# Dilated attention and retention layer on 8 cores: branch sums taken in as each branch leaves PSUM, squares for the softmax bound on another engine

## What was changed

Two parts. The branch sums are carried along: when a block of dilation 1 leaves PSUM, DVE adds the rows of dilation 16 (loaded from OB[1] by residue, four DMAs) instead of copying, and stores the sum to OB[0]; a block of dilation 4 then loads only OB[0], with one DMA, and DVE adds that. POOL's addition of the two is gone. SP issues the loads three blocks ahead, into a ring of four buffers; the first three are issued together behind block 15, once all stores of dilation 16 have landed. The other part moves the squares of the projection stage from POOL to DVE, at the same place in the order of work.

```diff
--- before.py
+++ after.py
@@ -296,7 +296,7 @@
     g_st = [ay.get(512, BF16) for _ in range(2)]
     o_st = [ay.get(512, F32) for _ in range(2)]
     xown = [ay.get(1024, BF16).rearrange("p (c t) -> p c t", c=8) for _ in range(3)]
-    ob_in = [[ay.get(VROW, F32) for _ in range(2)] for _ in range(2)]
+    ob_in = [ay.get(VROW, F32) for _ in range(4)]
     rden = [ay.get(8, F32) for _ in range(2)]
     att_st = [ay.get(512, BF16) for _ in range(2)]
 
@@ -773,6 +773,21 @@
         ins.then_inc(s_S, 1)
 
     def dve_first(e, own):
+        def squares(u):
+            what, g = u
+            for c in range(4):
+                m = 4 * norm_no[u] + c
+                e.wait_ge(s_eva, act_after[what, g, c])
+                if m >= 4:
+                    e.wait_ge(s_nmm, m - 3)
+                dst = sqb[c]
+                if what == "kT":
+                    src = KT[:, c, g * 512:(g + 1) * 512]
+                else:
+                    src = QT[:, c, :, (g - 4) * 128:(g - 3) * 128]
+                    dst = dst.rearrange("p (r a) -> p r a", r=4)
+                e.tensor_tensor(out=dst, in0=src, in1=src, op=ALU.mult).then_inc(s_sqd, 1)
+
         own.up(e.memset(onesf, 1.0))
         own.up(e.memset(S_f, 0.0))
         own.up(e.memset(S_b, 0.0))
@@ -784,6 +799,8 @@
                 dve_read(e, x)
             elif what == "state":
                 dve_state(e, x)
+            elif what == "squares":
+                squares(x)
             elif what == "norm":
                 i = norm_no[x]
                 e.wait_ge(s_nmm, 4 * (i + 1))
@@ -861,21 +878,6 @@
                 e.wait_ge(s_pj, place["vr", far_at[k - 4]] + 1)
             e.dma_start(out=xfar[k % 4].rearrange("p c t -> p (c t)"), in_=xt[tiles[far_at[k]][1]]).then_inc(s_xfar[k % 4], 16)
 
-        def squares(u):
-            what, g = u
-            for c in range(4):
-                m = 4 * norm_no[u] + c
-                e.wait_ge(s_eva, act_after[what, g, c])
-                if m >= 4:
-                    e.wait_ge(s_nmm, m - 3)
-                dst = sqb[c]
-                if what == "kT":
-                    src = KT[:, c, g * 512:(g + 1) * 512]
-                else:
-                    src = QT[:, c, :, (g - 4) * 128:(g - 3) * 128]
-                    dst = dst.rearrange("p (r a) -> p r a", r=4)
-                e.tensor_tensor(out=dst, in0=src, in1=src, op=ALU.mult).then_inc(s_sqd, 1)
-
         for q in range(4):
             load_cols(1, q)
             load_x(q)
@@ -900,8 +902,6 @@
             elif what == "load_x":
                 for k in x:
                     load_x(k)
-            elif what == "squares":
-                squares(x)
             elif what == "taps":
                 b = x
                 if b == 0:
@@ -1119,6 +1120,11 @@
     def ob_stored(n):
 
         return 16 * min(n, 8) + 64 * max(n - 8, 0)
+
+    def ob_landed(n):
+
+        k = n // 4 + 1
+        return 64 * min(k, 4) + 16 * max(k - 4, 0)
     NV = len(vt)
 
 
@@ -1154,8 +1160,7 @@
     s_pv = sem("att_values")
     s_od = sem("att_out_read")
     s_obw = [sem("branch_out_stored%d" % i) for i in range(2)]
-    s_obi = [sem("branch_out_in%d" % i) for i in range(2)]
-    s_obs = sem("branches_summed")
+    s_obi = [sem("branch_out_in%d" % i) for i in range(4)]
     s_rd = sem("denominators_inverted")
     s_at1 = sem("att_normed")
     s_attw = [sem("att_stored%d" % i) for i in range(2)]
@@ -1187,15 +1192,26 @@
                     e.dma_start(out=residue_rows(OB[0], base - 2048, r), in_=ob_st[b % 2][32 * r:32 * r + 32, :]).then_inc(s_obw[b % 2], 16)
             elif b > 32:
                 att_out(b - 33)
-            m = b - 30
-            if 0 <= m < 16:
-                if m % 4 == 0:
-                    for i in range(2):
-                        e.wait_ge(s_obw[i], ob_stored(10 + 2 * (m // 4)))
-                if m >= 2:
-                    e.wait_ge(s_od, 32 + m - 1)
+            for n in ((0, 1, 2) if b == 15 else (b - 13,)):
+                if b >= 15 and n < 32:
+                    sums_in(n)
+
+        def sums_in(n):
+
+            _, dil, base, _, _ = blocks[16 + n]
+            if n < 16:
                 for i in range(2):
-                    e.dma_start(out=ob_in[m % 2][i], in_=v_rows(OB[i], blocks[32 + m][2] - 2048, 4)).then_inc(s_obi[m % 2], 16)
+                    e.wait_ge(s_obw[i], ob_stored(8))
+            else:
+                for i in range(2):
+                    e.wait_ge(s_obw[i], ob_stored(10 + 2 * ((n - 16) // 4)))
+            if n >= 4:
+                e.wait_ge(s_od, 16 + n - 3)
+            if dil == 1:
+                for r in range(4):
+                    e.dma_start(out=ob_in[n % 4][32 * r:32 * r + 32, :], in_=residue_rows(OB[1], base - 2048, r)).then_inc(s_obi[n % 4], 16)
+            else:
+                e.dma_start(out=ob_in[n % 4], in_=v_rows(OB[0], base - 2048, 4)).then_inc(s_obi[n % 4], 16)
 
         values_in(1)
         e.dma_start(out=dmt, in_=c_dmt).then_inc(s_const2, 16)
@@ -1350,23 +1366,21 @@
 
     def dve_second(e):
         def out(b):
-            bi = blocks[b][0]
             o = pp[1].rearrange("p (two x) -> p two x", two=2)[:, :, 0:260]
             dst = ob_st[b % 2].rearrange("p (two x) -> p two x", two=2)
             e.wait_ge(s_pv, 2 * b + 2)
-            if b < 32:
-                if b >= 2:
-                    e.wait_ge(s_obw[b % 2], ob_stored(b // 2))
+            n, m = b - 16, b - 32
+            if 2 <= b < 34:
+                e.wait_ge(s_obw[b % 2], ob_stored(b // 2))
+            elif m >= 2:
+                e.wait_ge(s_at1, m - 1)
+            if n < 0:
                 e.tensor_copy(out=dst, in_=o).then_inc(s_od, 1)
             else:
-                m = b - 32
-                e.wait_ge(s_obs, m + 1)
-                if m < 2:
-                    e.wait_ge(s_obw[b % 2], ob_stored(16))
-                else:
-                    e.wait_ge(s_at1, m - 1)
-                e.tensor_tensor(out=dst, in0=ob_in[m % 2][0].rearrange("p (two x) -> p two x", two=2), in1=o,
+                e.wait_ge(s_obi[n % 4], ob_landed(n))
+                e.tensor_tensor(out=dst, in0=ob_in[n % 4].rearrange("p (two x) -> p two x", two=2), in1=o,
                                 op=ALU.add).then_inc(s_od, 1)
+            if m >= 0:
                 e.wait_ge(s_od, b + 1)
                 e.reciprocal(out=rden[m % 2], in_=ob_st[b % 2].rearrange("p (h d) -> p h d", h=8)[:, :, 64]).then_inc(s_rd, 1)
 
@@ -1432,10 +1446,6 @@
                 pool_combine(e, ("kr", P_OWN + i - 1))
             if r == 4 and own(i):
                 pool_combine(e, ("qr", P_OWN + i))
-            if H >= 64 and H % 2 == 0 and H < NH:
-                m = H // 2 - 32
-                e.wait_ge(s_obi[m % 2], 32 * (m // 2 + 1))
-                e.tensor_tensor(out=ob_in[m % 2][0], in0=ob_in[m % 2][0], in1=ob_in[m % 2][1], op=ALU.add).then_inc(s_obs, 1)
             if H >= 66 and H % 2 == 0:
                 n = H // 2 - 33
                 e.wait_ge(s_rd, n + 1)
@@ -1453,8 +1463,8 @@
     s_wup = [sem("wup_in%d" % i) for i in range(4)]
     s_lnp = sem("ln_params_in")
 
-    s_ot, s_at, s_xf = s_attw, s_olw, s_obw + s_obi
-    OT0, AT0, XF0 = 128, 128, (ob_stored(16), ob_stored(16), 256, 256)
+    s_ot, s_at, s_xf = s_attw, s_olw, s_obw + s_obi[0:2]
+    OT0, AT0, XF0 = 128, 128, (ob_stored(16), ob_stored(16), ob_landed(28), ob_landed(29))
     s_gt = [sem("gate_in%d" % i) for i in range(2)]
     s_gvar = sem("group_var")
     s_gsd = sem("group_sd")
```

## The program it belongs to

```python
DILATIONS = ((128, 1), (512, 4), (2048, 16))
...
def mix_dilations(branches):
    lse = jnp.stack([b[1] for b in branches], axis=-1)
    w = jax.nn.softmax(lse, axis=-1)
    return sum(w[..., i, None] * o for i, (o, _) in enumerate(branches))
...
        q_a, k_a, v_a, q_r, k_r, v_r, g_r = in_projection(hp, w_in[l])
        o_att = mix_dilations([dilated_branch_prompt(q_a, k_a, v_a, w, d, rel_bias) for w, d in DILATIONS])
        o_ret, st_p = retention_prompt(rotary(q_r, pos_p), rotary(k_r, pos_p) * DK_RET ** -0.5,
                                       v_r.astype(F32))
        y_ret = retention_output(o_ret, g_r)
```

## The kernel as it stood

| | us |
|---|---|
| median of 3 runs | 1312.72 (1304.49 to 1320.94) |
| profiled execution, its own time | 1305.73 |
| its span, the slowest core | 1304.2 (cores 1288.2 to 1304.2) |

### One profiled run, no edit

One profiled execution on the slowest core, in us unless ns is written; L12 is line 12 of the kernel. 1 busy time (PEld: TensorE's weight loads), 2 busy tenths in 40 slices (PEclk: granted clock), 3 DMA queues, 4 the chain that ended last, 5 costly groups with the idle time before them and its releaser, 6 DMA issues.

```text
span 1304.2 us, 22599 instructions; the slowest of 8 cores (1288.2 to 1304.2 us)
## 1 busy us (share of the span) xinstructions
PE 1072.6 (82%) x6998; PEld 542.7 (42%) x6998; DVE 563.0 (43%) x1394; ACT 369.9 (28%) x567; POOL 583.2 (45%) x704
## 2 busy tenths in 40 slices
PE   2687889999339999887534299998999899989995
PEld 1344546434215555544411144444444444444442
DVE  0132324223646788887647500486027702760022
ACT  0122222322004656665512223021321132213200
POOL 5374756553003344357611166232763277326722
PEclk9798999999669999999566699998999999999998
DMA  9889854875235667565579978122872178106401
GB/s 149 129 125 156 150 107 89 184 185 139 80 79 151 162 154 163 125 182 151 178 190 196 226 129 139 42 82 81 138 137 97 66 138 152 56 32 121 84 33 49
DMA packets 98587, 163.89 MB, mean 126 GB/s; under 512 B 11836, under 2 KB 54076, under 8 KB 97448
## 3 DMA queue, kind: packets, MB, share of 16 engines
q0 software_dynamic: 31952, 74.24, 35.4%
q1 hardware_dynamic: 64208, 79.79, 21.5%
q10 hardware_dynamic: 2312, 8.41, 1.6%
HBM read 196.74 MB, written 39.88 MB: 181 GB/s over the span
## 4 chain that ended last, share of the span: by engine, by line
PE 67%; DMA 10%; DVE 9%; issue 5%; POOL 4%; ACT 3%; SPq 1%; POOLq 1%; DVEq 0%; ACTq 0%
PE pp L1605 18%; PE pp L1632 17%; PE pp L571 13%; PE pp L547 5%; PE pp L1578 4%; DMA arenaZ<-GS 2%; DMA arenaX<-w_in 2%; PE pp L1244 2%; ACT arenaX L1321 1%; DMA arenaY<-c_cs 1%; PE pp L1621 1%; DMA vp<-arenaY 1%; DVE arenaX L1378 1%; POOL arenaX L849 1%; POOL gT L877 1%
## 5 line engine op out<-in xcount | busy, mean ns | idle before, releaser
L571 PE MATMUL pp<-arenaX,arenaY 128*128 128x512 bf16 (+2 forms) x1080 | 255.2, 384 | 17.8 <-DMA arenaX<-w_in 10.3
L1605 PE MATMUL pp<-arenaY 128*128 128x512 bf16 x1024 | 234.4, 388 | 13.1 <-ACT arenaY L1688 13.1
L1632 PE MATMUL pp<-arenaX,arenaY 128*128 128x512 bf16 x1024 | 223.1, 379 | 2.2 <-POOL arenaY L1856 2.2
L1856 POOL TENSOR_TENSOR arenaY<-arenaY 128x512 bf16<-128x512 f32 x128 | 132.7, 1037 | 99.9 <-ACT arenaY L1705 99.8
L571 PEld LDWEIGHTS pp<-arenaX,arenaY 128*128 128x128 bf16 x1080 | 100.9, 101 | 136.7 <-issue 47.4
L1605 PEld LDWEIGHTS pp<-arenaY 128*128 128x128 bf16 x1024 | 99.3, 99 | 132.1 <-issue 23.8
L1632 PEld LDWEIGHTS pp<-arenaX,arenaY 128*128 128x128 bf16 x1024 | 99.6, 98 | 121.2 <-issue 3.1
L1321 ACT ACTIVATE arenaX<-pp,negm 128x1024 bf16<-128x1024 f32 x96 | 107.1, 1116 | 135.4 <-PE pp L1244 125.2
L835 POOL TENSOR_TENSOR arenaY<-arenaY 128x256 bf16<-128x256 f32 (+4 forms) x76 | 47.1, 620 | 200.4 <-DVE arenaY L752 200.1
L1705 ACT ACTIVATE arenaY<-pp 128x512 f32<-128x512 f32 x128 | 76.4, 597 | 163.7 <-PE pp L1605 123.4
L1378 DVE TENSOR_TENSOR arenaX<-arenaX,arenaY 128x1024 bf16<-128x1024 bf16 x96 | 86.1, 897 | 57.2 <-ACT arenaX L1321 53.7
(11 more groups left out here) (195 smaller groups left out, 1492.0 us busy)
## 6 DMA issues: line engine op xcount, KB each, us to landing
arenaY<-w_up POOLq DMA_DIRECT2D x64, 512.0 KB, 5.8
arenaY<-xt POOLq DMA_DIRECT2D x49, 256.0 KB, 7.0
arenaX<-VV SPq DMA_DIRECT2D x69, 130.0 KB, 3.5
arenaY<-OB SPq DMA_DIRECT2D x32, 260.0 KB, 3.1
arenaX<-w_down POOLq DMA_DIRECT2D x8, 1024.0 KB, 16.0
arenaX<-w_in POOLq DMA_DIRECT2D x28, 256.0 KB, 16.5
arenaX<-xt POOLq DMA_DIRECT2D x26, 256.0 KB, 6.2
arenaZ<-xo SPq DMA_DIRECT2D x11, 512.0 KB, 4.1
```

The source lines that it names most:

```text
L571: ins = e.matmul(out[:, c0:512], lhsT=x_t[:, c, :], rhs=wj[j][:, c, c0:512], start=c == 0, stop=c == 7)
L1605: ins = e.matmul(ps[use % 4], lhsT=wup[rk % 4][:, k % 2, c, :], rhs=x1T[:, c, :], start=c == 0, stop=c == 7)
L1632: ins = e.matmul(ps[use % 4], lhsT=hT[:, c, t * 128:(t + 1) * 128], rhs=wdn[:, c, half * 512:(half + 1) * 512], start=c == 0, stop=c == 31)
L1856: e.tensor_tensor(out=hT[:, k, :], in0=relu_t[hk % 2], in1=relu_t[hk % 2], op=ALU.mult).then_inc(s_hT, 1)
```

## On the chip

Faster: a run takes 0.94% less time than it did.

| | before | after |
|---|---|---|
| median | 1313.29 us (13 runs) | 1301.73 us (13 runs) |
| ratio to before | | 0.9906 (95% interval 0.9882 to 0.993) |
| span of the profiled execution, slowest core | 1304.2 us | 1300.4 us |
| the same, mean of the 8 cores | 1297.0 us | 1291.2 us |

The kernel is 0.94% faster, about 12 us (1313.3 x 0.0094).

The account below looks back on a forecast made before the run. The prediction took PE as nearly full in both stages, with time lost where it waits for a chain through POOL. Squares 8 us and branch sums 7 us gave 15 us less, 1298 us, range 1281 to 1311.

Parts of the forecast that it names:

- 8 from the squares: Projection stage: POOL's four squares leave the chain of waits at three places, 3 us each, less 1 or 2 us.
- 7 from the branch sums: Attention stage: 9 us at the start of dilation 4, 1 or 2 in the last blocks, less 3 to 4 at block 16.
- other waits: Projection stage: waits that may take back 1 or 2 us of the 9 us won by moving the squares.
- The gain at dilation 4: Start of dilation 4: POOL waits for late loads with rotary work behind it; the 9 us too much goes.
- the last blocks: Last blocks of the attention: DVE has less company from POOL, 1 or 2 us less.
- The step that failed: Start of dilation 4: 19.4 us from block 30's pass to block 32's, against about 5.2 us a block, 9 too much.
- The cost at dilation 1: Block 16: a new wait for block 15's store and four loads, 8.5 us against 5.2 us of slack, 3 to 4 us.
- the way to a slower kernel: Dilation 1: SP's DMA issues take 4.4 of 5.2 us a block; if they slow, its stores hold up DVE's two buffers.
- the case that an issue slows to 0.57 us: Dilation 1: SP then needs over 5.5 us for a block, and the kernel ends at about 1320 us.

## Review

### Why the prediction was right, and which of its terms were not

Forecast were 15 us less, 8 from the squares and 7 from the branch sums; measured are 12 us less (ratio 0.9906, 0.9882 to 0.993; 0.9901 on another chip). The main cause of the gain is the move of the squares from POOL to DVE: alone it made the kernel 7 us faster (0.9947, 0.9926 to 0.9969). The branch sums alone made it about 2 us faster, which is not clear of zero (0.9984, 0.9965 to 1.0004): they win 7 us in the blocks of dilation 4 and lose 4.7 us in those of dilation 1.

**The squares: right in size, and in part by luck.** The prediction saw POOL's four squares on the chain of waits three times, took 3 us for each, and took off 1 or 2 us for other waits: 8 us. The mechanism was right. In the projection stage PE's waits for POOL fell from 13.4 us to 4.5 us, mean of the cores, up to 240 us: the 9 us. But new waits took back far more than 2 us, and a term that wasn't in the sum made up for a part of it: PE's own work became shorter, from 268.5 to 266.6 us up to the end of the stage for the same matmuls (266.5 us with the squares alone). Where PE had stood 3.59 us for POOL, the 16 matmuls behind it took 4.26 us; without the wait they took 2.76 us. The mean granted clock from 75 to 88 us was 0.87 to 0.91 of full speed in the three traces with POOL's squares, means of the cores, and 1.00 on every core in four traces with DVE's. A square takes DVE 479 ns, less than the 708 ns taken from a busy pass. The Trainium skill, "VectorE: DVE Perf Modes", section "The perf-mode tier table (the rule you actually need)", has a product of two bf16 tensors in SBUF in a twofold mode; the trace agrees in direction, as 128x512 takes 0.48 us on average with both operands in SBUF in bf16 (0.41 us in the median of the 48), and 0.68 us where an operand is f32 in PSUM.

**What was taken back was larger than the 1 or 2 us forecast.** PE's waits for DMAs of x tiles and bias rows between 88 and 240 us rose from 2.3 to 9.1 us in the trace of the whole change (8.0 us with the squares alone, 6.0 us in a second trace of the whole change, on four cores). Full DMA engines are the likely reason, but that isn't shown. They are busy 0.96 of the time from 90 to 165 us and 0.65 from there to 240 us, mean of the cores; but they were as busy in the first stretch before the change (0.96), and PE hardly waited for them then (2.3 us). With twelve pieces of the weights loaded over twice as many tiles, the same bytes, the kernel was about 0.5% faster than the whole change on the same chip (0.9852 against 0.9901 of the kernel before, intervals that just overlap), and the waits were 4.8 us. A part may be the latency of the loads; that wasn't tried apart. The end of the stage moves with these waits: at 9.1, 8.0 and 6.3 us of them it came at 325.6, 323.1 and 319.0 us, in three traces with DVE's squares, against 329.1, 330.0 and 329.2 us in three with POOL's. The trace of the changed kernel was at the late end, which may explain that the pair of traces shows 3.5 us for a part that was timed at 7.

**The branch sums: the sign was right, both sides of the sum were off, net 7 us forecast and 2 measured.** The gain at dilation 4 was forecast as 9 us at its start and 1 or 2 in the last blocks; measured are 7.0 us from the pass of block 31 to that of block 47 (89.5 to 82.5 us, mean of the cores). The step that failed is a reading of the chain: it was taken to go from the pass of block 30 at 560.75 us to that of block 32 at 580.19 us, 19.4 us for two blocks. The pass at 580.19 us is that of block 33; block 32's came at 572.4 us and isn't on the chain. So the 19.4 us held three blocks, 3.8 us more than three at 5.2 us. From the pass of block 31 to that of block 33 the change won 3.5 us, mean of the cores, where 9 were forecast, and 3.5 us from there to block 47, where 1 or 2 were. In the kernel before, POOL waited at 9 of its additions for loads, 17.3 us on one core, with the rotary work behind it. The mechanism was right: with POOL's additions left out of the kernel before, so that DVE adds one branch fewer, the stretch took 82.1 us and the kernel was 7 us faster (0.995, 0.9934 to 0.9965), with the loads where they were. A part of it may be a faster DVE, whose product with the bias table took 853 ns there against 897 ns with the additions.

**The cost at dilation 1 was forecast as one wait of 3 to 4 us at block 16; it is 4.7 us, and most of it is not that wait.** From the pass of block 15 to that of block 16 the loss is 2.0 us. The other 2.7 us are lost in blocks 16 to 31 (78.3 to 81.0 us). This is what the prediction named as the way to a slower kernel, in a mild form: SP issues four stores, four loads and about 1.5 more DMAs for a block of 5.2 us, and an issue takes 0.42 us and at times over 1 us, so SP is issuing 0.85 of the time (0.55 before) and the stores come late; the wait for them was 4.0 us on DVE, beside 3.5 us for the loads, on the slowest core. The forecast took 1320 us for the case that an issue slows to 0.57 us, which it read off four issues that in fact take 0.59 us in the mean; measured in these blocks are 0.47 us. With one load of the same bytes in place of four, SP is issuing 0.64 of the time and blocks 16 to 31 took 78.3 us again, at a DMA rate as high as with four (188 against 184 GB/s). So it is not the bytes, and most likely the number of issues; the order of the rows changed with it and wasn't varied alone. The Trainium skill, "DMA: Bandwidth & Descriptors", section "Issuing engines are not separate DMA queues", calls the sequencer's time for starting a DMA "usually small relative to the DMA itself". Here a single issue of 0.42 us is small beside the 2.8 us from issue to landing, as the page has it, but four take 1.7 us, and it is their sum that fills the queue.

What stays open: the parts alone multiply to 0.9931, 9 us, the whole gave 0.9906 and 0.9901, 12 us. The intervals overlap, so the 3 us between them may be chance; no run shows a way in which the parts help each other.

### What to carry to other kernels

An operation moved off an engine gains what stood behind it in that engine's order, and the gain ends at the next limit: ask ahead what it will be (here loads from DMA engines already busy 0.96 of the time in that stretch). A wait of PE can cost more than its length, as the matmuls behind it ran at a lower granted clock (4.26 us in place of 2.76 us behind a wait of 3.59 us). Count the DMA issues of a queue per step against the step's time: near 0.42 us each, ten of them fill 5 us, and try one DMA in place of four of the same bytes (here 2.7 us less in 15 blocks). And before pieces of a chain of waits are counted as steps of a loop, number them by the full list of that instruction, since the chain leaves out those that weren't late.

### What the runs showed of the hardware that was not expected

Three traces of kernels with the same projection stage, the squares on DVE, ended it at 325.6, 323.1 and 319.0 us in the mean of the cores; with POOL's squares three traces agreed within 0.9 us (329.1 to 330.0 us). So the end of a stage in which PE waits for DMAs varied by some 6 us from one execution to the next, about as much as the larger part of this change is worth. The share of the DMA engines alone doesn't tell such a stage: from 90 to 165 us it was 0.96 with either. Why the agreement is so much better with POOL's squares is not shown.

Matmuls behind a wait of 3.59 us took 1.5 times as long as the same ones without it (4.26 against 2.76 us for 16), at a mean granted clock of 0.90 from 75 to 88 us against 1.00.

A single DMA issue of SP usually takes about 0.4 us, but 3 to 4 in a hundred take over 1 us, in the kernel before as in the changed one and in every stage (up to 3.78 us before and 2.69 us after), so it isn't the full queue that makes them.
